# Turnings of the probabilities gathered into fewer slots, with the scores ahead of them

### What is the reference?

```python
def reference(x, mem, ...):
    h = x @ w_in[l]
    fq, fk, fv, ff, dq, dk, dv, cq, ck, cv = jnp.split(h, split_points, axis=-1)
    ...
    fox_out = fox_attention(heads(fq, FOX_HEADS), heads(fk, FOX_HEADS), heads(fv, FOX_HEADS), ff, b_f[l])
    ...
    diff_out = diff_attention(..., diff_slopes, lam, diff_norm_g[l], lam_init)
    dil_out = dilated_mixture_attention(heads(cq, DIL_HEADS), heads(ck, DIL_HEADS), heads(cv, DIL_HEADS), dil_slopes)
    mix = jnp.concatenate([fox_out, diff_out, dil_out], axis=2).reshape(B, S, MIX_W) @ w_o[l]
    x = layer_norm(ALPHA * x + mix, ln1_g[l], ln1_b[l])
    x = layer_norm(ALPHA * x + memory_cross_attention(x, mem, w_mq[l], w_mkv[l], w_mo[l]), ln2_g[l], ln2_b[l])
    x = layer_norm(ALPHA * x + conv_glu_ffn(x, w_up[l], conv_w[l], conv_b[l], w_down[l]), ln3_g[l], ln3_b[l])

def diff_attention(q, k, v, slopes, lam, norm_g, lam_init):
    ...
        p = jax.nn.softmax(s, axis=-1)
        w = p[:, :, 0] - lam * p[:, :, 1]
        return jnp.einsum('bhqk,bkhd->bqhd', w.astype(v.dtype), v)
    ...
    return (rms_norm(out, norm_g) * (1.0 - lam_init)).astype(v.dtype)
```

### Which lines change?

The functions that tie a head's turning to one slot are replaced by tables: which heads are turned in which slot, and where weighing, sums of squares, division and copies stand. The turnings of slots 2 to 9 and 12 to 16, one in each, go to slots 2, 4, 5, 6, 9, 12, 14 and 16. In each slot TensorE's order becomes sum of squares, weighing, scores, turnings, instead of sum of squares, weighing, turning, scores. `prob_t` has four buffers instead of two, and some turnings go to PSUM banks 0, 2, 3 and 7 instead of 6.

```diff
--- before.py
+++ after.py
@@ -247,16 +247,18 @@
     return slot - 2 if STEPS_A <= slot - 2 < HEADS else None
 
 
-def turn_step(slot):
-
-    if 0 <= slot - 2 < STEPS_A:
-        return slot - 2
-    return slot - 4 if STEPS_A <= slot - 4 < HEADS else None
+TURNED_IN = {2: [0], 4: [1, 2], 5: [3], 6: [4], 9: [5, 6, 7], 12: [8, 9], 14: [10, 11], 16: [12]}
+WEIGHED_IN = {5: 0, 6: 1, 10: 2, 12: 3, 14: 4, 16: 5}
+SUMMED_IN = {6: 0, 12: 1}
+NORMED_IN = {2: [0], 3: [1], 4: [2], 5: [3], 6: [4], 7: [5], 8: [6], 9: [7], 12: [8, 9], 14: [10, 11]}
+KEPT_IN = {6: 0, 7: 1, 11: 2, 13: 3, 15: 4}
+SQUARED_IN = {6: 0, 11: 1}
+SCALED_IN = {7: 0, 13: 1}
 
 
 
 S_BANK = [4 + m % 2 for m in range(N_MAPS)]
-T_BANK = [2 if s in (HEADS - 3, HEADS - 1) else 6 for s in range(HEADS)]
+T_BANK = [{2: 7, 6: 3, 7: 2, 9: 3, 11: 0, HEADS - 3: 2, HEADS - 1: 2}.get(s, 6) for s in range(HEADS)]
 O_BANK = [3 if p == PAIRS - 1 else 7 for p in range(PAIRS)]
 WO_BANKS = [0, 1]
 MO_BANKS = [4, 5]
@@ -312,7 +314,7 @@
         gate_raw = sb("gate_raw", [P, KT * FOX])
         prob_rows = sb("prob_rows", [P, 4 * SEQ])
         prob = prob_rows[0:NQ, :].rearrange("p (s k) -> p s k", s=4)
-        prob_t = sb("prob_t", [P, 2, TT, NQ])
+        prob_t = sb("prob_t", [P, 4, TT, NQ])
         q_hi = sb("q_hi", [P, KT, NQ], F32R)
         q_lo = sb("q_lo", [P, KT, NQ], F32R)
         act_flat = sb("act_flat", [P, KT * NQ + spare])
@@ -671,6 +673,8 @@
                     if j >= 4 and half == 0:
 
                         pe.wait_ge([v_evac_act, v_evac_vec][bank % 2], 2 + bank // 2 + 1)
+                        if bank in (2, 3):
+                            pe.wait_ge(prob_t_ready, 8 if bank == 2 else 10)
                     for k in range(4 * half, 4 * half + 4):
                         if n <= 1 and k == 0:
                             pe.wait_ge(first_half_lo[n], 1)
@@ -786,8 +790,12 @@
                 b = last_before(T_BANK, s)
                 if b is not None:
                     pe.wait_ge(prob_t_ready, b + 1)
-                if T_BANK[s] == 2:
+                if T_BANK[s] == 2 and s > STEPS_A:
                     pe.wait_ge(k_evac, 7)
+                if s in (6, 7):
+                    pe.wait_ge([v_evac_act, v_evac_vec][T_BANK[s] % 2], 4)
+                if s == 11:
+                    pe.wait_ge(k_evac, 5)
                 if s in RMS_STEPS:
                     pe.wait_ge(rms_scaled, 2 * RMS_STEPS.index(s) + 1)
                 pe.wait_ge(normed, s + 1)
@@ -802,7 +810,7 @@
 
 
                 p = steps[0] // 2
-                pe.wait_ge(prob_t_ready, steps[-1] + 1)
+                pe.wait_ge(prob_t_ready, max(steps[-1], 2) + 1)
                 if steps[0] % 2 == 0:
                     b = last_before(O_BANK, p)
                     if b is not None:
@@ -818,7 +826,7 @@
                         head = ORDER[s]
                         r = (head % 2) * HD
                         mm = pe.matmul(ps[r:r + HD, O_BANK[p], 0:NQ], v_tok[:, t, head * HD:(head + 1) * HD],
-                                       prob_t[:, s % 2, t, :], start=(t == 0), stop=(t == TT - 1))
+                                       prob_t[:, s % 4, t, :], start=(t == 0), stop=(t == TT - 1))
                 mm.then_inc(pv_done, len(steps))
 
             def sum_squares(p):
@@ -833,21 +841,21 @@
                 if slot_n < HALVES:
                     key_value_unit(GROUP_B + slot_n // 2, slot_n % 2, turn_queries if slot_n == 0 else None)
                 elif slot_n == HALVES:
+                    pe.wait_ge(prob_t_ready, 12)
                     pe.wait_ge(k_evac, 6)
                     pe.wait_ge(o_evac, 5)
                     pe.wait_ge(o_normed, DIFF // 2)
                     for n in range(3):
                         project("wo", n, in_hi, in_lo, WO_BANKS)
-                s = turn_step(slot_n)
-                if s is not None:
-                    if s in RMS_STEPS:
-                        sum_squares(RMS_STEPS.index(s))
-                    if s >= 2 and s % 2 == 0:
-                        weigh_values((s - 2, s - 1))
-                    turn(s)
+                if slot_n in SUMMED_IN:
+                    sum_squares(SUMMED_IN[slot_n])
+                if slot_n in WEIGHED_IN:
+                    weigh_values((2 * WEIGHED_IN[slot_n], 2 * WEIGHED_IN[slot_n] + 1))
                 s = score_step(slot_n)
                 if s is not None and (is_diff(s) or s % 2 == 0):
                     scores((MAPS_OF[s][0], MAPS_OF[s][0] + 1))
+                for s in TURNED_IN.get(slot_n, []):
+                    turn(s)
 
 
 
@@ -1230,9 +1238,9 @@
 
             def keep_probs(s):
                 act.wait_ge(turned, s + 1)
-                if s >= 2:
-                    act.wait_ge(pv_done, s - 1)
-                act.activation(prob_t[:, s % 2, :, :], ps[:, T_BANK[s], 0:TT * NQ].rearrange("p (t q) -> p t q", t=TT),
+                if s >= 4:
+                    act.wait_ge(pv_done, s - 3)
+                act.activation(prob_t[:, s % 4, :, :], ps[:, T_BANK[s], 0:TT * NQ].rearrange("p (t q) -> p t q", t=TT),
                                ACT.Copy).then_inc(prob_t_ready, 1)
 
             def square(p):
@@ -1248,21 +1256,20 @@
                 act.activation(sq[:, p, :], sq[:, p, :], ACT.Exp, scale=-0.5).then_inc(rms_scaled, 1)
 
             for slot_n in range(HALVES):
+                if slot_n in SQUARED_IN:
+                    square(SQUARED_IN[slot_n])
                 if slot_n >= 1 and score_step(slot_n - 1) is not None:
                     for t in taken_up(score_step(slot_n - 1)):
                         exps(t)
-                s = turn_step(slot_n)
-                if s is not None and s >= 3 and (s - 3) // 2 in RMS_PAIRS and s % 2 == 1:
-                    square(RMS_PAIRS.index((s - 3) // 2))
-                if s in RMS_STEPS:
-                    find_rms(RMS_STEPS.index(s))
+                if slot_n in SUMMED_IN:
+                    find_rms(SUMMED_IN[slot_n])
                 if slot_n == HALVES // 2 - 1:
                     keep_values(1)
                 if slot_n % 2 == 1:
                     round_strip(GROUP_B + PARTS + slot_n // 2)
                     if slot_n >= HALVES // 2:
                         keep_keys(slot_n // 2)
-                if s is not None:
+                for s in TURNED_IN.get(slot_n, []):
                     keep_probs(s)
             round_strip(FIRST_WO + 4)
             keep_probs(HEADS - 4)
@@ -1647,20 +1654,19 @@
             for slot_n in range(HALVES):
                 if slot_n in (10, 12, 14):
                     low_keys(slot_n // 2 - 1)
+                if slot_n in KEPT_IN:
+                    keep_output(KEPT_IN[slot_n])
                 if slot_n >= 1 and score_step(slot_n - 1) is not None:
                     for t in taken_up(score_step(slot_n - 1)):
                         score(t)
-                s = turn_step(slot_n)
-                if s is not None:
+                for s in NORMED_IN.get(slot_n, []):
                     norm(s)
-                    if s >= 3 and s % 2 == 1:
-                        keep_output((s - 3) // 2)
                 if slot_n >= 1 and score_step(slot_n - 1) is not None and 4 <= score_step(slot_n - 1) + 3 < HEADS:
                     make_bias(score_step(slot_n - 1) + 3)
                 if slot_n % 2 == 0 and slot_n < HALVES and GROUP_B + PARTS - 1 + slot_n // 2 < N_EARLY:
                     split_low(GROUP_B + PARTS - 1 + slot_n // 2)
-                if s is not None and s - 1 in RMS_STEPS:
-                    scale_output(RMS_STEPS.index(s - 1))
+                if slot_n in SCALED_IN:
+                    scale_output(SCALED_IN[slot_n])
                 if slot_n == HALVES // 2 - 1:
                     keep_values(1)
                 if slot_n in (10, 12, 14):
```

### Where does the old version spend its time?

One profiled execution on the slowest core, in us unless ns is written; L12 is line 12 of the kernel. 1 busy time (PEld: TensorE's weight loads), 2 busy tenths in 40 slices (PEclk: granted clock), 3 DMA queues, 4 the chain that ended last, 5 costly groups with the idle time before them and its releaser, 6 DMA issues.

```text
span 318.9 us, 4820 instructions; the slowest of 8 cores (317.7 to 318.9 us)
## 1 busy us (share of the span) xinstructions
PE 307.8 (97%) x1749; PEld 212.5 (67%) x1749; DVE 204.4 (64%) x422; ACT 171.6 (54%) x311; POOL 23.8 (7%) x21
## 2 busy tenths in 40 slices
PE   8999999999999999998999999999899999999991
PEld 7778878566777777665369999976565555555530
DVE  3621343796969568796014447798799999877243
ACT  3653122675466344560125558574599977776240
POOL 0039900600000000000000000000000000000000
PEclk9999999999999999999999999999999999999997
DMA  7999987297200042479999970999999999999801
GB/s 161 299 294 358 330 309 201 91 319 263 66 0 2 0 134 67 132 236 274 309 344 325 352 273 20 290 306 340 335 345 349 300 307 344 347 341 332 269 0 33
DMA packets 21302, 74.91 MB, mean 235 GB/s; under 512 B 2517, under 2 KB 2645, under 8 KB 20957
## 3 DMA queue, kind: packets, MB, share of 16 engines
q1 hardware_dynamic: 20538, 71.29, 69.0%
q10 hardware_dynamic: 741, 3.32, 3.4%
HBM read 74.32 MB, written 0.27 MB: 234 GB/s over the span
## 4 chain that ended last, share of the span: by engine, by line
PE 91%; DVE 5%; issue 2%; ACT 1%; POOL 0%; DVEq 0%; POOLq 0%; ACTq 0%
PE ps L1073 20%; PE ps L683 14%; PE ps L703 11%; PE ps L742 9%; PE ps L1102 6%; PE ps L945 5%; PE ps L873 4%; PE ps L1005 4%; PE ps L661 3%; PE ps L780 2%; PE ps L989 2%; PE ps L956 2%; PE ps L795 2%; PE ps L820 2%; PE ps L654 1%
## 5 line engine op out<-in xcount | busy, mean ns | idle before, releaser
L1148 ACT ACTIVATE w_hi<-ring 128x1024 fp32r<-128x1024 f32 x51 | 53.4, 1060 | 30.4 <-PE ps L683 8.9
L1469 DVE TENSOR_TENSOR w_lo<-ring,w_hi 128x1024 fp32r<-128x1024 f32 x45 | 55.0, 1244 | 9.7 <-ACT w_hi L1148 9.1
L683 PE MATMUL ps<-x_hi,w_hi 128*128 128x512 f32 x64 | 26.2, 410 | 0.1
L703 PE MATMUL ps<-w_hi,x_hi 128*128 128x512 f32 x64 | 25.9, 405 | 0.0
L683 PE MATMUL ps<-x_hi,w_lo 128*128 128x512 f32 x64 | 25.0, 391 | 0.0
L703 PE MATMUL ps<-w_hi,x_lo 128*128 128x512 f32 x64 | 25.0, 391 | 0.0
L683 PE MATMUL ps<-x_lo,w_hi 128*128 128x512 f32 x64 | 25.0, 391 | 0.0
L703 PE MATMUL ps<-w_lo,x_hi 128*128 128x512 f32 x64 | 25.0, 390 | 0.0
L1228 ACT ACTIVATE prob_rows<-prob_rows,neg_max 66x512 f32<-66x512 f32 x20 | 14.3, 717 | 13.7 <-DVE neg_max L1599 13.7
L1401 ACT ACTIVATE bias_rows<-ps,cols 128x64 f32<-128x64 f32 x44 | 15.1, 405 | 10.2 <-PE ps L1082 10.1
L1528 DVE TENSOR_TENSOR k_lo<-ps,k_hi 128x512 fp32r<-128x512 f32 x8 | 5.5, 692 | 21.9 <-ACT k_hi L1154 21.9
(11 more groups left out here) (246 smaller groups left out, 668.2 us busy)
## 6 DMA issues: line engine op xcount, KB each, us to landing
ring<-stream SPq DMA_DIRECT2D x97, 512.0 KB, 10.9
extra<-stream SPq DMA_DIRECT2D x19, 512.0 KB, 13.4
prob_rows<-stream SPq DMA_DIRECT2D x6, 512.0 KB, 13.4
forget_rows<-stream SPq DMA_DIRECT2D x6, 512.0 KB, 13.7
x_raw<-x_window SPq DMA_DIRECT2D x8, 256.0 KB, 7.7
ring<-stream SPq DMA_DIRECT2D x4, 256.0 KB, 8.1
mem_t<-mem_cols ACTq DMA_DIRECT2D x1, 1024.0 KB, 10.9
mem_tok<-mem_rows ACTq DMA_DIRECT2D x1, 1024.0 KB, 15.8
```

What stands on the lines that cost most here:

```text
L683: mm = pe.matmul(ps[:, bank, :], w[:, rows], x[:, k, :], start=(k == 0 and t == 0), stop=(k == KT - 1 and t == 2))
L703: mm = pe.matmul(ps[:, tok, :], x[:, 2 * q + k, ts], w[:, cs], start=(q == 0 and k == 0 and t == 0), stop=(q == 3 and k == 1 and t == 2))
L1148: act.activation(part(True, n), slot(u), ACT.Copy).then_inc(part_hi, 1)
L1469: vec.tensor_tensor(part(False, n), slot(u), part(True, n).bitcast(F32), ALU.subtract)\
```

### How fast was the old version?

| | |
|---|---|
| time, three executions | 321.63, 323.05, 364.98 us (median 323.05) |
| the profiled execution | 318.9 us span on core 5, its slowest; the eight cores 317.7 to 318.9 us |
| granted TensorE clock | mean 0.993 on core 5 |
| TensorE busy | 307.8 us (97%) |
| VectorE busy | 204.4 us (64%) |
| ScalarE busy | 171.6 us (54%) |
| the attention stage | about 72 to 146 us |
| TensorE busy in 84 to 92, 92 to 100, 100 to 108, 108 to 116 us | 8.00, 8.00, 7.66, 8.00 us |
| turnings in the stage (L795) | 64 matmuls in 16 sets, 72 to 146 us |
| chain that ended last | TensorE 91%, VectorE 5% |

### What did the forecast say?

TensorE was taken to set the time from 72 to 146 us; savings of 0.45 + 0.6 + 0.56 + 0.3 = 1.9 us turn 323.05 into 321.2 us, between 319.4 and 323.2 us in 8 cases of 10.

### Did it help?

The edit hardly moved the run time (-0.39%).

The changed kernel took 321.07 us (median) against 322.13 us for the kernel before in the same series of runs; the ratio is 0.9961, interval 0.9942 to 0.998, so 1.26 us less, between 0.64 and 1.87 us. The ratio leaves out the few disturbed executions (351 to 365 us; both kernels have them), and it isn't the quotient of the medians, which differ by 1.06 us.

The account below looks back on a forecast made before the run.

Parts of the forecast that it names:

- 0.09 us in seven slots, 0.6 us: Slots with both scores and turning: scores ahead save one border of about 0.09 us in each of seven, 0.6 us.
- 0.3 us from the first turning's wait for VectorE: Slot 2: the first turning's weight load waits for VectorE; scores ahead, 0.8 us of TensorE's work, remove it, saving 0.3 us.
- 0.56 us from the turning of slot 7: Slot 7: the last differential head's turning waits 0.21 us for VectorE; moving it two slots down saves 0.56 us.
- the key units wait only for copies a slot old: Second stage: its key units wait only for copies a slot old; no time was counted for this.
- 0.45 us expected from five borders: Turnings: thirteen groups become eight, so five borders of 0.09 us go, 0.45 us saved.
- no cheaper by company: Grouped turnings: two sets take 0.49 us, one 0.21 us; a set gets no cheaper, only its border goes.
- The way to the other side: Slots 4, 9, 12, 14: last head not yet divided, 0.56 us wait each; 2.2 + 1 us lost, 324.3 us; no separate chance.

### Why the prediction came near in size and was wrong in two of its terms

The prediction was 321.2 us, a gain of 1.9 us from 323.05 us; measured were 321.07 us and a gain of 1.26 us (0.64 to 1.87) from 322.13 us. That the two times are so close is partly luck: over more runs the kernel before came out 0.9 us faster than the median of three that the prediction started from, and the predicted gain was too large by half. The attention stage by itself, from the first matmul of the scores to the first of the last weighing of values, gained 1.08 us (72.38 to 71.30 us), with each length the same on all eight cores within 0.05 us; the numbers below are of this stage. A slot is the place behind 12 matmuls of a half unit, where TensorE takes up small work: a turning (four transposes of one head), a weighing of values, scores. A gap is the time from the start of the last matmul of one half unit to the start of the second matmul of the next, with the small work between them.

- **Main cause: the order in a slot, not the gathering.** With the order alone changed in the old kernel (scores ahead of the turning) the stage fell by 0.69 us (72.38 to 71.69 us); with the turnings gathered and the old order kept it fell by 0.04 us (72.34 us); with both by 1.08 us (71.30 us). The effects support each other: the order alone makes the turning of slot 3 wait 0.26 us for VectorE's division, and the gathering moves that turning away; the gathering alone makes a turning of slot 14 wait 0.14 us for VectorE, and the order removes that.
- **What the order changes.** A slot with weighing, turning and scores has a gap of 2.51 us in the old order and of 2.36 us in the new one, the same matmuls in both. That is 0.14 or 0.15 us in each of five slots, 0.73 us. The prediction estimated 0.09 us in seven slots, 0.6 us, and no row showed that order: it came near in sum by luck, since the five slots with a weighing gain more and the two without one gain nothing by it (1.75 us in either order). It is a matter of which kinds of matmul meet, since the turned row was ready 2.2 us earlier. Without a weighing the old order has the turning right behind the unit, 0.23 us after its last matmul, where scores or a weighing come after 0.32 us; that makes up for the rest.
- **Slot 2.** The prediction took 0.3 us from the first turning's wait for VectorE, since the scores ahead would fill it. The gap fell by 0.34 us (2.08 to 1.74 us, medians of the cores); with the old order put back it returned (2.08 us). This step was right.
- **The failed step: 0.56 us from the turning of slot 7.** The prediction read the wait of that turning, and the late start of the unit behind it, as the turning's doing. Nothing was gained: the gap is 1.47 us with and without it. The unit behind it, the first of the second keys, waits for ScalarE's copy of the values out of its PSUM bank; 0.78 us of idle time carry that name once the turning is gone. The prediction had it that the key units wait only for copies a slot old, but ScalarE starts this one at 100.36 us in the changed kernel, 0.42 us behind the start of slot 7's last matmul, and the unit starts at 101.11 us. With the turning put back into slot 7 the stage fell from 71.30 to 71.04 us, so the move cost 0.26 us where a gain of 0.56 us was expected. With that copy allowed half a unit earlier, the gap fell to 0.94 us and the stage to 70.76 us.
- **The gathering, 0.45 us expected from five borders.** A turning that joins others costs 0.25 us and a lone one 0.30 us, so a border here is worth 0.05 us and not 0.09. The prediction had rows for this: 0.21 us for one set and 0.49 us for two, so 0.28 us for the second. It read them as "no cheaper by company" and still counted 0.09 us for each border gone, as if the second set took 0.21 us. The kernel with the gathering alone shows the sum. Three borders give 0.05 us each (slots 3, 8 and 13) and that of slot 15 nothing (0.72 - 0.46 = 0.26 us for its turning, as much as it costs in slot 14). A weighing that moved from slot 8, ahead of a turning, to slot 10, ahead of scores, gives 0.14 us: it adds 1.52 - 0.76 = 0.76 us to the gap there and 2.11 - 1.49 = 0.62 us here. Against this stand 0.25 us of the turning taken out of slot 7's wait and 0.14 us of the wait in slot 14. That leaves about nothing, as the 0.04 us measured.
- **Not foreseen.** The new order puts the turning of slot 16 later. ScalarE copies its rows, then has a strip, two exponentials and a second copy to do without a pause, and the next weighing waits for that second copy: its gap grew from 1.21 to 1.39 us (1.37 us with the order alone changed).
- **The way to the other side** was that the last turning of each gathered slot waits for VectorE, 0.56 us each. It did not happen: with the scores ahead of them, the gaps of slots 12 and 14 are the sum of their parts (2.79 - 2.54 and 2.62 - 2.36 us for a second set, 0.25 and 0.26). With the old order put back it did in one slot: slot 14's gap is 2.90 us there, 0.14 us over its parts.

The sum of what was measured: -0.73 (order, five slots), -0.35 (slot 2), -0.15 (three borders), -0.14 (the weighing moved to slot 10), +0.25 (slot 7's turning), +0.18 (late weighing) gives -0.94 us, which is also the sum of the changes of all gaps on core 7. The stage lost 1.08 us. The remaining 0.14 us lies inside the half units, in changes of up to 0.05 us each, and its cause is not shown.

### What carries over to other kernels?

A wait shown at one instruction may hide a longer one of its successor: ask what the next instruction waits for before counting the first wait as a gain. Small work is cheapest inside a wait that is there anyway, and taking it out to tidy it up makes it cost its full length. Where several kinds of small matmuls share a slot, try their order before their number, and put the one that waits for another engine last; then look for the instructions that this makes arrive too early, and for work on other engines that it makes start too late.

### What did the runs show of the hardware?

- A change between kinds of matmuls costs by which two kinds meet, not one price for each. Within a unit the step is 0.23 us. From the unit's last matmul it takes 0.23 us to a turning (106.44 to 106.67 us in the changed kernel) but 0.32 us to scores (79.35 to 79.67 us) or a weighing (86.84 to 87.16 us with the order alone changed); the second matmul of the unit follows its first by 0.31 or 0.32 us behind turnings and by 0.34 us behind scores. The weight loads go with this: in the changed kernel the load for the first scores of slot 2 starts at 79.66 us, 0.01 us before its matmul at 79.67, while loads inside the unit start 0.23 us before theirs (79.12 and 79.35 us), and so does the load of the turnings of slot 9, right behind a unit (106.44 and 106.67 us).
- The Trainium skill, "TensorE: Matmul & The Clock Gate", section "Step-by-step: what each phase is for", says that TensorE pulls a weight load ahead of matmuls in flight, if the row groups don't conflict or the load goes to the background buffer. The trace agrees inside the units, with the 0.23 us, and from a unit to a turning (0.23 us in slot 9 of the changed kernel, 0.13 us in slot 3 of the kernel before); at the borders to scores, to a weighing, from scores to a turning and back to the unit, the load started 0.00 to 0.03 us ahead of its matmul. Which of the conditions fails there no run here tells. A wait instruction in the program can't be the whole reason, since the turnings of slot 9 have one ahead of them too.
- The attention stage repeats to about 0.1 us over the eight cores of one run, and gaps that a change does not touch repeat within 0.03 us from kernel to kernel, while the stretch ahead of it ran from 71.0 to 74.8 us over the cores of these runs. Effects of 0.05 to 0.3 us, hopeless in the total, can be read from a single profile when both ends of the measure lie behind the start-up.
